# Mixture-of-experts loop: blocks ordered by token count, with widths 176, 144 and 128 by position

## The diff under test

Experts are ranked by token count, and block r of the first 32 belongs to the expert of rank r. Positions 0 to 2 are 176 columns wide, 3 to 17 are 144, the rest 128, in three loops without a branch. What an expert has beyond the width of its position goes into further blocks of 128 behind the first 32. Every one of the first 32 blocks has 192 rows of `y_rows` to itself; the part of `y_rows` behind them is filled with zeros, 34 stores during the earlier projection `rkv`. The first expert is known only when the table is made, so the first weight loads move from the end of `project_norm_route` to the start of `experts`: one piece at once, the next three after the first rows have arrived. The operations that give each token's rows their places, and those that divide the gates, move behind the table, into `experts` before VectorE's first transposes.

```diff
-NARROW = 144
-WINDOWS = NE + NE // 8 * T_ALL // WINDOW
+MIDDLE = 144
+LEAST = 128
+LARGE, MEDIUM = 3, 18
+WINDOWS = NE + TOPK * T_ALL // LEAST
+BEHIND = (NE + 1) * SLOTS
...
@@ project_channels (called so for rkv), SyncE's queue
+                    for place, arrived in behind[3 * (c - 2):3 * (c - 1)]:
+                        sp.dma_start(place, empty[0:place.shape[0]]).then_inc(arrived, 16)
...
@@ project_norm_route, SyncE's queue
-                sp.wait_ge(pe_steps.sem, pe_steps.value(cell(LAST, TT - 1)))
-                for c in range(4):
-                    sp.dma_start(pieces[:, c], I["w1"][0][0, :, c * 512:(c + 1) * 512]
-                                 .rearrange("(k p) n -> p k n", p=P)).then_inc(loaded[c], 16)
...
@@ project_norm_route, VectorE, behind the counts
+                dve.tensor_tensor(larger[:], key[:].unsqueeze(1).to_broadcast([P, NE, NE]),
+                                  key[:].unsqueeze(2).to_broadcast([P, NE, NE]), ALU.is_gt).then_inc(*dve_steps.step("larger"))
                 follows()
+                dve.tensor_reduce(R.rank[:], larger[:], AX, ALU.add).then_inc(*dve_steps.step("rank"))
...
-                dve.tensor_tensor(place[:], place[:], shift[:, 2, :].unsqueeze(1).to_broadcast([P, TT, NE]), ALU.add).then_inc(*dve_steps.step("rows"))
-                follows()
-                dve.tensor_tensor(chosen[:], chosen[:], place[:].unsqueeze(2).to_broadcast([P, TT, TOPK, NE]), ALU.mult).then_inc(*dve_steps.step("spots"))
-                follows()
-                dve.tensor_reduce(index_f[:].rearrange("p t j -> p (t j)"), chosen[:].rearrange("p t j e -> p (t j) e"), AX, ALU.add
-                                  ).then_inc(*dve_steps.step("row_sum"))
...
@@ experts, SyncE's queue
+                for c in range(4):
+                    if c == 1:
+                        sp.wait_ge(x_in, 16 * GROUPS)
+                    load(owner_of(sp, 0), c, 0)
+                sp.wait_ge(filled, 16 * len(range(BEHIND, ROWS, P)))
...
@@ experts, VectorE (the new function's 15 operations cut to those on all tokens)
+                def places_of_rows():
+                    dve.tensor_tensor(past[:], R.place[:], limit[:].unsqueeze(1).to_broadcast(tokens), ALU.is_ge).then_inc(*dve_rows.step("past"))
+                    dve.tensor_tensor(R.place[:], R.place[:], start[:].unsqueeze(1).to_broadcast(tokens), ALU.add).then_inc(*dve_rows.step("from_start"))
+                    dve.tensor_tensor(past[:], past[:], jump[:].unsqueeze(1).to_broadcast(tokens), ALU.mult).then_inc(*dve_rows.step("moved"))
+                    dve.tensor_tensor(R.place[:], R.place[:], past[:], ALU.add).then_inc(*dve_rows.step("rows"))
+                    dve.tensor_tensor(R.chosen[:], R.chosen[:], R.place[:].unsqueeze(2).to_broadcast([P, TT, TOPK, NE]), ALU.mult).then_inc(*dve_rows.step("spots"))
+                    dve.tensor_reduce(R.index_f[:].rearrange("p t j -> p (t j)"), R.chosen[:].rearrange("p t j e -> p (t j) e"), AX, ALU.add
+                                      ).then_inc(*dve_rows.step("row_sum"))
...
+                places_of_rows()
                 turn_x(0)
...
@@ experts, TensorE
-                with pe.Fori(0, windows) as r:
-                    e = owner_of(pe, r)
-                    middle = pe.value_load(R.middle[0:1, ds(e, 1)], min_val=0, max_val=WINDOWS)
-                    with pe.If(r < middle):
-                        window(r, N)
-                    with pe.Else():
-                        window(r, NARROW)
+                for begin, end, width in ((0, LARGE, N), (LARGE, MEDIUM, MIDDLE), (MEDIUM, windows, LEAST)):
+                    with pe.Fori(begin, end) as r:
+                        window(r, width)
```

More of the change, by code:

```diff
@@ L129, in project_channels @@
         split_low = S.steps("split_low", tiles)
+        if behind:
+            empty, emptied = S.sb("empty", [P, T]), S.sem("emptied")
         if mu is not None:
@@ L141, in _ @@
                                  .rearrange("(k p) n -> p k n", p=P)).then_inc(w_in[c % 2], 16)
+                    if behind and c == 2:
+                        sp.wait_ge(emptied, 1)
+                    for place, arrived in behind[3 * (c - 2):3 * (c - 1)]:
+                        sp.dma_start(place, empty[0:place.shape[0]]).then_inc(arrived, 16)
                 for place, source, arrived in also:
@@ L161, in _ @@
                     ins.then_inc(*multiplied.step(tiles[c]))
+            @block.gpsimd
+            def _(pool):
+                if behind:
+                    pool.memset(empty[:], 0.0).then_inc(emptied, 1)
+                    pool.wait_ge(emptied, 1)
             @block.scalar
@@ L1763, in project_norm_route @@
         weights = S.sb("weights", [P, 8, NE])
-        base, number, room = (S.sb(n, [P, NE]) for n in ("base", "number", "room"))
+        base, number = (S.sb(n, [P, NE]) for n in ("base", "number"))
+        room = R.room
         earlier, ones = S.sb("earlier", [P, P]), S.sb("ones", [P, P])
@@ L1769, in project_norm_route @@
         best, index = S.sb("best", [P, TT, 8]), S.sb("index", [P, TT, 8], U32)
-        index_f, dest = S.sb("index_f", [P, TT, TOPK]), S.sb("dest", [P, TT, TOPK])
+        index_f, dest = R.index_f, S.sb("dest", [P, TT, TOPK])
         spot_at = S.sb("spot_at", [P, TT, TOPK], I32)
-        place, spot = S.sb("place", [P, TT, NE]), S.sb("spot", [P, 2, TOPK, NE])
-        share, listed = S.sb("share", [P, 2, NE], I32), S.sb("listed", [P, 2, NE])
-        blocks, blocks_i = S.sb("blocks", [P, NE]), S.sb("blocks_i", [P, NE], I32)
+        place, spot = R.place, S.sb("spot", [P, 2, TOPK, NE])
+        counts, key, reverse = S.sb("counts", [P, NE]), S.sb("key", [P, NE]), S.sb("reverse", [P, NE])
+        wide, mid, less = S.sb("wide", [P, NE]), S.sb("mid", [P, NE]), S.sb("less", [P, NE])
         over, over_i = S.sb("over", [P, NE]), S.sb("over_i", [P, NE], I32)
[L1776 to L1779, removed]
+        first = R.spill
+        window, ahead, beyond, reach = (S.sb(n, [P, 1]) for n in ("window", "ahead", "beyond", "reach"))
+        own, begun, hot, spilled = S.sb("own", [P, NE]), S.sb("begun", [P, NE + 1]), S.sb("hot", [P, NE]), S.sb("spilled", [P, NE])
+        origin, moved = S.sb("origin", [P, NE]), S.sb("moved", [P, 2, NE])
         column, diagonal = S.sb("column", [P, 3]), S.sb("diagonal", [P, 3, TABLE])
@@ L1792, in project_norm_route @@
         rows_out = [S.sem(f"rows_out{j}") for j in range(2)]
-        made = S.steps("made", ["zeros", "number", "room", "token", "ones", "earlier", "triangle", "window"])
+        made = S.steps("made", ["zeros", "number", "room", "reverse", "token", "ones", "earlier", "triangle", "window", "ahead", "reach"])
         steps_of = range(TT + 5)
@@ L1815, in project_norm_route @@
                              at(s, 4, "logits", "best", "index", "float", "lead", "chosen", "member", "before") +
[L1816 to L1822, removed]
+                             at(s, 5, "place", "spot", "dest", "at")] +
+                            ["zero", "beyond", "offset", "key", "count", "larger", "rank", "wide", "mid", "cap", "less", "over", "over_int",
+                             "over_float", "scan", "first", "own", "begun", "origin", "spilled", "hot", "owner_of", "source_of", "columns",
+                             "source", "diagonal0", "diagonal1", "diagonal2", "owner_int", "source_int", "offset_int"])
         with nc.Block() as block:
@@ L1953, in enlist @@
                     dve.wait_ge(pe_steps.sem, pe_steps.value(f"rank{t}"))
-                    dve.tensor_scalar(share[:, t % 2, :], rank[:, t % 2, :], 1.0 / WINDOW, -(WINDOW - 1) / (2 * WINDOW),
-                                      ALU.mult, ALU.add).then_inc(*dve_steps.step(f"share{t}"))
                     dve.tensor_tensor(place[:, t, :], rank[:, t % 2, :], room[:], ALU.add).then_inc(*dve_steps.step(f"place{t}"))
                     follows()
-                    dve.scalar_tensor_tensor(listed[:, t % 2, :], share[:, t % 2, :], float((NE - 1) * WINDOW), place[:, t, :],
-                                             ALU.mult, ALU.add).then_inc(*dve_steps.step(f"listed{t}"))
-                    follows()
-                    dve.tensor_tensor(spot[:, t % 2], chosen[:, t], listed[:, t % 2, :].unsqueeze(1).to_broadcast([P, TOPK, NE]),
+                    dve.tensor_tensor(spot[:, t % 2], chosen[:, t], place[:, t, :].unsqueeze(1).to_broadcast([P, TOPK, NE]),
                                       ALU.mult).then_inc(*dve_steps.step(f"spot{t}"))
@@ L1996, in _ @@
                         enlist(s - 5)
-                dve.memset(first[:], 0.0).then_inc(*dve_steps.step("zero"))
-                dve.memset(begin[:], 0.0).then_inc(*dve_steps.step("begin_zero"))
+                dve.memset(first[:], float(NE)).then_inc(*dve_steps.step("zero"))
+                dve.tensor_scalar(beyond[:], window[:], -float(NE), 0.0, ALU.add, ALU.max).then_inc(*dve_steps.step("beyond"))
+                follows()
```

(105 more changed lines are left out.)

36 lines of the change are left out of this document (11 added, 25 removed).

## What the kernel has to compute

```python
def moe_ffn(h, w_router, b_router, w1, b1, w2, b2):      # 1024 tokens, 32 experts
    logits = (xt @ w_router + b_router).astype(jnp.float32)
    top_vals, top_idx = lax.top_k(logits, TOP_K)          # TOP_K = 4
    gates = jax.nn.softmax(top_vals, axis=-1)
    ...
    def expert_block(args):
        tok, e = args
        hid = x_pad[tok] @ w1[e] + b1[e]                  # w1[e]: 1024 x 2048
        return clamped_swiglu(hid) @ w2[e] + b2[e]        # w2[e]: 1024 x 1024
    ...
    y = y.reshape(n_rows, D) * row_gate[:, None].astype(y.dtype)
    out = jax.ops.segment_sum(y, row_tok, num_segments=T + 1)[:T]
```

## The kernel as it stood

| what | value |
|---|---|
| time, median of 3 runs | 3006.99 us (3004.78 to 3008.68) |
| span of the profiled execution | 3010.3 us |
| TensorE busy over the span | 2740.5 us (91%) |
| VectorE busy over the span | 1097.6 us (36%) |
| matmuls of the up-projection (L2380) | 1035.4 us, 8192 records |
| matmuls of the down-projection (L2403, L2392) | 389.2 and 133.2 us |
| first and last matmul record of L2380 start at | 1375.0 and 2906.6 us |
| DMA moved | 548.03 MB, mean 182 GB/s |

### One profiled run, no edit

How to read it: one execution, slowest core, us unless ns; L and a number is a source line. 1 busy time by engine, 2 the same in 40 slices (tenths; PEclk the granted TensorE clock), 3 DMA queues, 4 the chain that set the end, 5 groups by cost and what they waited for, 6 DMA issues and landing times. The chain is left out here.

```text
span 3010.3 us, 50893 instructions
## 1 busy us (share of the span) xinstructions
PE 2740.5 (91%) x19900; PEld 2579.3 (86%) x19901; DVE 1097.6 (36%) x2466; ACT 654.6 (22%) x1239; POOL 520.1 (17%) x745
## 2 busy tenths in 40 slices
PE   7998899799979898967999999999999999999980
PEld 6885687388879777967999999999999999999980
DVE  2108422457753315262322222322323222232328
ACT  3218512233331323111111111111111111111111
POOL 0000001444420000053121212122121211212114
PEclk9998999789999999978999999999999999999995
DMA  7110011000013011147887888888888889887877
GB/s 250 33 29 15 22 49 29 8 21 20 20 28 115 29 56 38 38 153 246 302 298 271 281 274 291 305 298 302 297 303 292 303 296 303 294 299 264 300 235 277
DMA packets 343267, 548.03 MB, mean 182 GB/s; under 512 B 40304, under 2 KB 124656, under 8 KB 343152
## 3 DMA queue, kind: packets, MB, share of 16 engines
q1 hardware_dynamic: 323824, 503.98, 49.4%
q0 software_dynamic: 19360, 42.87, 4.8%
HBM read 505.49 MB, written 41.31 MB: 182 GB/s over the span
## 5 line engine op out<-in xcount | busy, mean ns | idle before, releaser
L2380 PE MATMUL experts_up<-experts_xs,g_pieces 128*128 128x144 f32 (+1 forms) x8192 | 1035.4, 289 | 31.9 <-DVE experts_xs L2309 31.0
L2380 PEld LDWEIGHTS experts_up<-experts_xs,g_pieces 128*128 128x128 f32 x8192 | 1028.9, 197 | 38.1 <-issue 37.7
L2403 PE MATMUL experts_down<-experts_hs,g_across 128*128 128x144 f32 (+1 forms) x3072 | 389.2, 288 | 0.0
L2403 PEld LDWEIGHTS experts_down<-experts_hs,g_across 128*128 128x128 f32 x3072 | 386.1, 190 | 0.0
L2264 POOL DMA_INDIRECT experts_x<-h_rows,experts_index x198 | 191.7, 968 | 1099.3 <-DVE experts_xs L2309 1044.5
L2339 DVE TENSOR_SCALAR experts_glu<-experts_up,experts_bias 128x176 f32<-128x176 f32 x256 | 102.3, 400 | 674.3 <-PE experts_up L2380 674.3
L2289 ACT ACTIVATE experts_sig<-experts_glu 128x352 f32<-128x352 f32 x128 | 63.6, 497 | 967.1 <-DVE experts_lin L2341 967.1
L2296 ACT ACTIVATE experts_yT<-experts_down,experts_bias 128x176 f32<-128x176 f32 x256 | 103.5, 407 | 381.8 <-PE experts_down L2403 240.8
L2330 DVE COPY experts_bias<-g_bias 128x24 f32 x32 | 5.8, 182 | 391.9 <-ACT experts_yT L2296 391.9
L2392 PE MATMUL experts_down<-experts_hs,g_across 128*128 128x144 f32 (+1 forms) x1024 | 133.2, 288 | 0.0
L2392 PEld LDWEIGHTS experts_down<-experts_hs,g_across 128*128 128x128 f32 x1024 | 130.1, 190 | 0.0
(11 more groups left out here) (410 smaller groups left out, 4033.1 us busy)
## 6 DMA issues: line engine op xcount, KB each, us to landing
g_pieces<-in_w_dram SPq DMA_DIRECT2D x132, 2048.0 KB, 8.1
g_across<-in_w_dram SPq DMA_DIRECT2D x64, 2048.0 KB, 9.5
y_rows<-experts_y SPq DMA_DIRECT2D x132, 192.0 KB, 3.9
g_across<-in_w_ckv_dram SPq DMA_DIRECT2D x8, 1024.0 KB, 10.1
h_raw<-in_w_in_dram SPq DMA_DIRECT2D x15, 512.0 KB, 3.8
m_u<-in_x_dram SPq DMA_DIRECT2D x8, 512.0 KB, 10.5
g_across<-in_w_in_dram SPq DMA_DIRECT2D x8, 512.0 KB, 4.0
lower_rows<-chunk_ab SPq DMA_DIRECT2D x8, 512.0 KB
```

The source lines that it names most:

```text
L2380: ins = pe.matmul(up[:, u % 4, l * N:l * N + w], raw[c][:, k, at:at + 255:2], xs[:, k, 0:w], start=(k == 0), stop=(k == 7), skip_group_che ...
L2403: ins = pe.matmul(down[:, n % 4, 0:w], raw[4 + n // 4][:, k, (n % 4) * P:(n % 4 + 1) * P], hs[:, k, 0:w], start=(k == 0), stop=(k == 7), s ...
```

## A guess before measuring

The prediction took TensorE to bound the kernel in the expert loop, busy 98.91 of 99 us. Its sum was 3007 - 74 (narrower blocks) - 7 (earlier start) + 7 (side costs) = 2933 us, range 2914 to 2966.

## Measured

Faster: a run takes 0.84% less time than it did.

| what | before | after |
|---|---|---|
| time, median of 4 runs each | 3007.84 us | 2983.52 us |
| ratio | | 0.9916, 95% interval 0.9901 to 0.9931 |
| span of the profiled execution | 3010.3 us | 2986.7 us |
| up to the first store of `h_rows` | 1265.95 us | 1271.78 us |
| from there to the first expert matmul | 109.0 us | 124.7 us |

The change takes 24 us, not the 74 us of the forecast. The four stretches add up to the difference of the spans: +5.8 + 15.7 - 45.7 + 0.6 = -23.6 us.

The account below looks back on a forecast made before the run.

Parts of the forecast that it names:

- narrower blocks: In the expert loop, 14 blocks cut from 144 to 128 columns were to save 14 x 5.3 = 74 us.
- side costs: 7 us added: 5 us for DMA shortfall in the expert loop, 2 us for the zero fill in the earlier projection.
- The start of the expert loop: Between routing and first expert matmul, several waits gone were to start the loop about 7 us earlier.
- the chain of VectorE: At the start, row-place operations (one of 1.22 us) leave the path; new ranking adds two of about 1.2 us each.
- The price of a block of 128 columns: In the expert loop, 109 to 110 ns a record pair, so 42.1 us a block, against 47.4 us at 144 columns.
- a row of transposes at 107 ns: Eight TensorE transposes at 128 columns, read as showing 107 ns each, a basis for the pair's price.
- scaling by columns: In the expert loop, a pair was to shorten with its columns, from 123 ns at 144 to 109 to 110 at 128.
- The widths: Expert blocks: 3 of 176 columns, 15 of 144, 14 of 128, provided at most 18 experts hold over 128 tokens.
- the 5 us charged for it: In the expert loop, DMA comes level with TensorE (41.7 us a block at full share); most shortfall absorbed, 5 us charged.
- the 2 us charged: In the earlier projection, the zero fill was to cost 2 us.

## Review

### Why the prediction was wrong

The forecast was 74 us less from narrower blocks, 7 us less from an earlier start, and 7 us more from side costs, 2933 us in sum, with a range of 2914 to 2966. The kernel came to 2983.5 us, faster as forecast, but by a third of the amount. Two steps failed.

- **The start of the expert loop: forecast 7 us earlier, measured 15.7 us later** (124.7 us after the first store of `h_rows`, 109.0 before). The forecast looked at the chain of VectorE and at the weight loads and passed over the scatter addresses. The change moved the experts' token lists from 704 to 4096 bytes apart, and with that the routing's scatters of 4-byte token numbers land late: GpSimd goes on 24 us after the last of them, against 4.3 us with the old distance. With the lists' distance alone put back, the time was 2960.5 us and the loop started 101.5 us after the first store; so the distance costs 23.2 us. Put alone into the kernel before, the distance made it 1.0% slower (interval 0.8 to 1.2%). At 4160 or 4352 bytes the loss was gone (one run each), so it is not the wide spread of the lists. Beside the scatters the stores of `h_rows` slow down as well: DMA engines at a share of 0.75 instead of 0.17 for the same 60 GB/s, 68.2% of the time with the stores' queue and 6.8% with the scatters'. Why writes 4096 bytes apart land late stays open; during the last 20 us of the wait the trace has no DMA packet.

  Once the distance is put back the loop starts 7.5 us earlier than before. The size agrees with the 7 us forecast, but in part by luck. The forecast took the gain from VectorE's chain. Counted from the first store, VectorE is done 9.9 us earlier than before, but in this kernel and in the one before GpSimd reaches the barrier last: its wait after the last scatter falls from 10.0 to 4.3 us, as no weight loads run beside the scatters any more (read from the two traces, not tried alone), and 1.8 us come from elsewhere in the start.

  The Trainium skill's "DMA: Bandwidth & Descriptors", section "Latency and other measured facts", tells of slow copies at large power-of-two row pitches in HBM, at 2 MiB and more, where a padding of 192 bytes did not help and 4 KiB did. For the 4-byte writes here the runs show the loss already at 4096 bytes, and 64 bytes a list are enough to lift it; the measurement decides.

- **The price of a block of 128 columns: forecast 42.1 us, measured 44.44 us.** The forecast took 109 to 110 ns a pair of weight load and matmul, from a row of transposes at 107 ns and from scaling by columns. Measured are 117.8 ns in the up-projection and 111.6 ns in the down-projection. Against 47.36 us before, 14 blocks thus save 14 x 2.92 = 41 us, 33 us less than forecast. At 128 columns the columns no longer set the pace: with 112 columns in the same blocks they took 44.45 us, no less. In the up-projection the weight load sets it: the load reads every second column, and with neighbouring columns instead the pair fell to 111.7 ns and the block to 42.88 us. The stride is thus 1.56 us a block, 22 of the 33 us. That the floor of 111.6 ns without a stride is the weight load too is argued, not shown; a fixed cost of each pair would look the same. Scaling by columns hid that the limit had changed hands. The transposes were the wrong row to read: one of them leaves one record (64 of them left 64) and a float32 matmul leaves two, so the work is not the same. The same trace had float32 matmuls of 128 columns in the cross-attention at 111.5 ns a pair, which gives 42.8 us a block without a stride, against the 42.88 us measured. Why the transposes run at 107 ns was not tried. The Trainium skill's "TensorE: Matmul & The Clock Gate", section "LDWEIGHTS (loading the stationary operand)", puts a load at its columns over 1.2 in ns, which by its figure is an estimate of 107 ns for 128 columns; the loop here shows 111.6 ns without a stride and 117.8 with one.

- **What held.** The widths: 3 blocks of 176, 15 of 144 and 14 of 128, and no further block. DMA: it came to a share of 0.91 and 318 GB/s, TensorE waited for no weights, and the 5 us charged for it were not spent; with the up-projection reading neighbouring weight columns, at 329 GB/s, TensorE did not wait either. The zero fill of `y_rows`: the earlier projection that it runs beside, up to the next stage's first load, grew from 167.96 to 168.79 us, 0.8 us of the 2 us charged. Not in the forecast was that the blocks of 144 are 0.3 us shorter, about 5 us on 15 blocks; that the branch is gone is the likely reason.

So the main cause of the small gain is twofold and measured: 33 us missing in the 14 blocks of 128 columns, which take 44.44 us instead of 42.1 because fewer columns no longer shorten them, and 23 us lost in the routing's scatters, because the lists lie 4096 bytes apart. Together these are 56 us, and the result is 50 us above the forecast. The shorter blocks of 144 (5 us) and the charges not spent (6 us) make up for some of it; the stages ahead add 6 us, and they vary by as much from run to run.

### What to carry to other kernels

When a change alters a layout in DRAM, look at the address arithmetic as closely as at the order of the work: a distance of 4096 bytes between lists that are filled side by side with 4-byte writes cost 23 us, and 16 more entries a list gave it back. When columns are cut, look for the width at which they stop setting the pace, in a row of the same operation with the same weight access, stride and all, before multiplying a saving per column by the number of matmuls. Read the closing wait of every engine before a barrier, not only that of the busiest engine: here VectorE was done at 1344.3 us, and the barrier opened at 1373.5 us, when GpSimd's scatters had landed.

### What the runs showed of the hardware

- Scatters into lists 4096 bytes apart and transfers beside them slow each other: in the kernel before, with the distance alone changed, early weight loads run beside the scatters, and the wait at the end of the routing is 37.9 us, against 24.2 us in the changed kernel without such loads. In 29 us of this wait (1341 to 1370) the DMA engines are full (a share of 1.03) and move 67 GB/s. The four weight pieces land 57.9 us after their issue in the median, against 24.4 us with the lists 704 bytes apart.
- Float32 matmuls of 128 columns with weights read without a stride run at 111.5 to 111.7 ns a pair in three places (cross-attention, down-projection, up-projection with neighbouring columns), and with 112 columns the down-projection is no faster.
- A weight load that takes every second of 256 float32 columns makes a pair 6.1 ns longer (117.8 against 111.7 ns) where it sets the pace; at 144 columns, where it does not, the same stride costs nothing (472.9 us busy either way).
- A share of 0.95 of the DMA engines at 329 GB/s was reached without TensorE waiting for a weight.
